# Entry of a transformer-layer kernel on one Trainium2 core: first x tile loaded and split by token blocks, other columns of the first weight pieces in two parts, six x buffers instead of four

## Chip, cores and metric

The kernel runs on one core of a Trainium2 chip. The metric is the device time of one execution in microseconds (us), as the median of several runs. A profiled execution gives, besides, the start and duration of every instruction and every transfer.

## What is computed

One inference step of a decoder layer for 1024 prompt tokens and 64 sample tokens (together 1088 columns, `TOK`), model width 1024. Only the entry matters here:

```python
h = rms_norm(x, attn_norm_g)                  # over the 1024 channels
z = h @ w_in                                  # columns: q | k | v | a | gate
u = a * sigmoid(gate)                         # the convolution's input
# ... depthwise convolution, dilated attention, output projection, SwiGLU FFN
```

The kernel multiplies x by the gain alone and the matrix after it, and brings the factor 1/rms of each token in when it takes the product out of PSUM. So the first matmuls need x times gain, and the sums of squares only later.

## The kernel before

Every fp32 operand is split into a high half (rounded to the fast matmul type) and a low half (the remainder), and each product is three matmuls: high times high, high times low, low times high (`mm3`, lines 448 to 452). For the entry, x lies transposed in eight depth tiles of 128 channels by 1088 tokens (`xT[k]`, k = 0 to 7, 544 KB each).

The first column pair (c = 0: 128 columns of a, 128 of the gate) runs over k outside and over three token blocks inside (`BLOCKS`: 364, 362, 362 columns), two sides each: 18 matmuls for each k, into six PSUM banks (lines 844 to 857). During k = 6 and k = 7 small matmuls on the added squares are put between them (`x_square_sums`, line 824, and `rstd_rows`, line 833). The other three pairs (lines 859 to 866) run block by block over all k. The order on every engine is written out by hand, and engines wait for each other with semaphores.

The way of the entry's data:

- **Weights.** Pieces 0 (side a) and 1 (gate) of 128 x 1024. Their first 128 columns, those for k = 0, are loaded on ScalarE's queue (line 1249, 64 KB each), cut into high half by ScalarE (line 1254) and low half by VectorE (`first_low`, lines 1671 and 1672). The other 896 columns, 448 KB each, come on SP's queue right after x tile 0 (line 515) and are cut after x tile 0 (`high_rest`, line 1238, and line 1679). TensorE waits for all of them in front of k = 1 (lines 845 and 846).
- **x.** SP issues the gains (line 510), tile 0, the two weight rests, tiles 1 to 3 (lines 511 to 515), and then tiles 4 to 7 into the same four buffers `xr`, each when the low half and the square of the tile four before are done (lines 516 to 519). Weight pieces 2 and 3 and eleven small constants follow on SP (lines 520 to 527).
- **ScalarE** (lines 1256 to 1264) makes the high half of tile k, times gain, and then the square of tile k - 1 (line 1246); after tile 0 the two weight rests stand in the square's place.
- **VectorE** (lines 1673 to 1682) makes the low half of tile k (line 1675), after tile 0 the two low rests, and from k = 2 on adds the square of tile k - 1 to the running sum `rb` (`add_x_square`, line 1665; the first square is written straight into it). A square waits until its buffer, one of two, has been added.
- **TensorE** starts with 18 warm-up matmuls of ones (line 821), waits for the low halves of the small weight pieces (line 823), and waits for `x_lo` of the whole tile in front of each k (line 847).

The lines that decide the entry's order on TensorE:

```python
for k in range(KT):
    if k == 1:
        pe.wait_ge(w_lo, 2)
    pe.wait_ge(x_lo, k + 1)
    for g in range(3):
        for side in range(2):
            last = ag(0, g, side, k)
```

Of the kernel before, what the change touches and what calls it, by code (L numbers as in the profile page):

```python
# [5 lines left out]
F32 = mybir.dt.float32  # L6
F32R = mybir.dt.float32r
ALU = mybir.AluOpType
ACT = mybir.ActivationFunctionType
# [3 lines left out]
P = 128  # L13
D = 1024
KT = D // P
SEQ, NB_S, TS = 1024, 8, 8
NS = NB_S * TS
TOK = SEQ + NS
# [15 lines left out]
PC = 1024  # L34
# [13 lines left out]
BLOCKS = [(0, 364), (364, 362), (726, 362)]  # L48
# [160 lines left out]
def hymba_layer(nc, w_stream, w_ffn, xT, kT_c, v_c, cache_k, cache_v, stT, g1, g2, qg, kg, kgcol, cw, cb, lg, lb,  # L209
# [3 lines left out]
    with ExitStack() as ctx:  # L213
# [3 lines left out]
        def sem(name):  # L217
            return ctx.enter_context(nc.semaphore(name))
# [18 lines left out]
        def place(at, name, shape, dt=F32):  # L237

            with ExitStack() as s:
                if at:  # L240
                    s.enter_context(nc.sbuf_tensor(f"below_{name}", [P, at // 4], F32))
                return s.enter_context(nc.sbuf_tensor(name, shape, dt))
# [7 lines left out]
        A0 = W0 + 3 * SLOT  # L250
# [17 lines left out]
        ws3 = place(SK0, "ws3", [P, 3, 2, PC], F32R)  # L268
        ws1 = place(AO0, "ws1", [P, 2, PC], F32R)
        xr = place(B0, "xr", [P, 4, TOK])  # L270
        xq = place(B0 + 4 * ROW, "xq", [P, 2, TOK])
        rb = place(B0 + 6 * ROW, "rb", [P, TOK])
        glu_g = place(A0, "glu_g", [P, 364])
# [97 lines left out]

        g_in, c_in = sem("gain_in"), sem("consts_in")
        x_in = [sem(f"x_in{k}") for k in range(KT)]
        x_hi, x_lo = sem("x_hi"), sem("x_lo")
        xsq, x_ac, x_ss = sem("x_squares"), sem("x_squares_added"), sem("x_square_sums")
        ms_x, rs_x = sem("x_meansq"), sem("x_rstd")
        rb_t, rb_s = sem("rstd_turned"), sem("rstd_rows")
        raw_in = [sem(f"raw_in{i}") for i in range(3)]
        k0_in, k0_hi, k0_lo = [sem("first_k_in0"), sem("first_k_in1")], sem("first_k_hi"), sem("first_k_lo")
        w_hi, w_lo = sem("w_hi"), sem("w_lo")  # L380
        mem_s, zero_s, q_g, t_zero = sem("memsets"), sem("zeroed"), sem("q_gain_scaled"), sem("psum_zeroed")
        ag_mm, ag_ga, ag_sig, ag_aa, ag_u = (sem("ag_mm"), sem("ag_gate"), sem("ag_sigmoid"), sem("ag_a"),
# [46 lines left out]
        def ag_w(n):  # L429

            w = ws1 if n % 4 == 3 else ws3[:, n % 4]
            return w[:, 0, :], w[:, 1, :]

        def raw_of(n):

# [65 lines left out]
        def _(sp):  # L501
# [5 lines left out]
                    sp.wait_ge(w_lo, earlier[-1] + 1)  # L507
                sp.dma_start(dst, w_stream[n]).then_inc(s, 16)

            sp.dma_start(g1s, g1).then_inc(g_in, 16)  # L510
            for k in range(4):
                sp.dma_start(xr[:, k, :], xT[k]).then_inc(x_in[k], 16)
                if k == 0:
                    for n in range(2):
                        sp.dma_start(raw[:, n, P:PC], w_stream[n, :, P:PC]).then_inc(raw_in[n], 16)
            for k in range(4, KT):
                sp.wait_ge(x_lo, k - 3)
                sp.wait_ge(xsq, k - 3)
                sp.dma_start(xr[:, k % 4, :], xT[k]).then_inc(x_in[k], 16)
            for n in range(2, 4):  # L520
                piece(n)
            for dst, src in ((ident[:], ident_d), (g2s, g2), (qgs, qg), (kgs[:], kg),
# [286 lines left out]
        def _(pe):  # L809
# [33 lines left out]

            for k in range(KT):
                if k == 1:
                    pe.wait_ge(w_lo, 2)
                pe.wait_ge(x_lo, k + 1)
                for g in range(3):
                    for side in range(2):
                        last = ag(0, g, side, k)  # L850
                        if side == 1 and k == KT - 1:
                            last.then_inc(ag_mm, 1)
                        part = {(KT - 2, 2, 0): 0, (KT - 2, 2, 1): 3, (KT - 1, 0, 0): 6}.get((k, g, side))
                        if part is not None:
                            x_square_sums(range(part, part + 3))
                    if k == KT - 1:
                        rstd_rows(((), range(0, 8), (8,))[g])
# [372 lines left out]
        def _(act):  # L1230
# [4 lines left out]
                act.wait_ge(s, nth)  # L1235
                act.activation(cut_to(n)[0], src, ACT.Copy).then_inc(w_hi, 1)

            def high_rest(n):

                act.wait_ge(raw_in[n], 16)  # L1240
                act.activation(cut_to(n)[0][:, P:PC], raw[:, n, P:PC], ACT.Copy).then_inc(w_hi, 1)

            def x_square(k):
                if k >= 3:
                    act.wait_ge(x_ac, k - 2)
                act.activation(xq[:, k % 2, :] if k else rb[:], xr[:, k % 4, :], ACT.Square).then_inc(xsq, 1)

            for n in range(2):
                act.dma_start(raw[:, n, 0:P], w_stream[n, :, 0:P]).then_inc(k0_in[n], 16)
# [3 lines left out]
                act.wait_ge(k0_in[n], 16)  # L1253
                act.activation(cut_to(n)[0][:, 0:P], raw[:, n, 0:P], ACT.Copy).then_inc(k0_hi, 1)
            act.wait_ge(g_in, 16)
            for k in range(KT):
                act.wait_ge(x_in[k], 16)
                act.activation(xh[:, k, :], xr[:, k % 4, :], ACT.Copy, scale=g1s[:, k:k + 1]).then_inc(x_hi, 1)  # L1258
                if k == 0:
                    high_rest(0)  # L1260
                    high_rest(1)
                else:
                    x_square(k - 1)
            x_square(KT - 1)
            high(2)
            high(3)
# [371 lines left out]
        def _(dve):  # L1638
# [31 lines left out]

            for n in range(2):
                first_low(n, slice(0, P), k0_hi, k0_lo)
            for k in range(KT):
                dve.wait_ge(x_hi, k + 1)
                dve.scalar_tensor_tensor(out=xl[:, k, :], in0=xr[:, k % 4, :], scalar=g1s[:, k:k + 1],
                                         in1=xh[:, k, :].bitcast(F32), op0=ALU.mult, op1=ALU.subtract).then_inc(x_lo, 1)
                if k == 0:
                    for n in range(2):
                        first_low(n, slice(P, PC), w_hi, w_lo)
                if k >= 2:  # L1680
                    add_x_square(k - 1)
            add_x_square(KT - 1)
# [619 lines left out]
```

## Time and profile before

| | |
|---|---|
| median of 3 runs | 1249.0 us (1248.91 to 1249.51) |
| the profiled execution, its own time | 1249.65 us |
| its span, first to last instruction | 1247.9 us |
| TensorE busy | 1235.0 us |
| VectorE / ScalarE / GpSimd busy | 850.9 / 458.1 / 509.3 us |

In the rows of the trace PE is TensorE's matmuls, PEld its weight loads, DVE VectorE, ACT ScalarE, POOL GpSimd and SP the engine that issues most loads; a "q" behind a name (SPq, ACTq) marks the issue of a transfer. L1258 is line 1258 of the kernel. Times are us from the start of the span. In a timeline the first two numbers are start and duration, and the bracket at the end gives the idle time before the instruction and what ended it. A duration reaches some 0.1 us into the next instruction of the same engine, so the distance of two starts is what one costs in a row. Matmuls overlap more: their starts lie 0.17 us apart, their durations are 0.33.

### The profile page before, as it was taken

The page shows a single profiled execution, that of the slowest core. Times are in us where ns is not written, and L with a number is a line of the kernel's source. Part 1 is how long each engine was busy: PE and PEld are TensorE (multiplying, and loading weights), DVE is VectorE, ACT ScalarE, POOL GpSimd, SP SyncE. Part 2 cuts the span into 40 slices and gives each one's busy share as a digit, 9 for nine tenths or more (in the row PEclk, how much of TensorE's full clock was granted, in tenths as well). Part 3 has the DMA queues.
Part 4 walks back from the last instruction along what each step waited for, and adds up shares of the span by engine and source line. Part 5 has one row for each costly group of instructions (what it writes and reads, how often), then busy time and mean ns, then how long its engine had stood idle before and what let it go on. Part 6 is the DMA issues. An engine that isn't in the chain of part 4 may idle for free.

```text
span 1247.9 us, 26310 instructions
## 1 busy us (share of the span) xinstructions
PE 1235.0 (99%) x9696; PEld 1181.2 (95%) x9696; DVE 850.9 (68%) x1622; ACT 458.1 (37%) x1042; POOL 509.3 (41%) x426
## 2 busy tenths in 40 slices
PE   8999999999999999999999999999999999999999
PEld 8999978888887799999999999999999999999998
DVE  7699898998978755997464646464555464555546
ACT  7212545555455363454231413231323232232320
POOL 0232533332320025446463546454645545545540
PEclk9999999999999999999999999999999999999999
DMA  7225053434337120014343332424151516121213
GB/s 246 81 56 164 28 181 119 130 119 142 111 124 285 35 68 18 1 35 136 102 135 99 94 115 78 152 67 168 46 189 39 197 34 202 34 67 34 67 42 143
DMA packets 60737, 130.47 MB, mean 105 GB/s; under 512 B 15600, under 2 KB 28400, under 8 KB 60144
## 3 DMA queue, kind: packets, MB, share of 16 engines
q1 hardware_dynamic: 55648, 128.90, 31.4%
q10 hardware_dynamic: 5024, 0.68, 0.3%
q8 instruction: 43, 0.70, 0.2%
q14 instruction: 22, 0.18, 0.1%
HBM read 120.09 MB, written 43.28 MB: 131 GB/s over the span
## 4 chain that ended last, share of the span: by engine, by line
PE 94%; DVE 3%; ACT 1%; DMA 1%; issue 1%; SPq 0%; POOL 0%; DVEq 0%
PE ps L450 28%; PE ps L451 27%; PE ps L452 27%; PE ps L946 2%; PE ps L915 1%; PE ps L981 1%; PE ps L988 1%; DVE uc L1654 1%; DMA xr<-in_xT 1%; PE ps L911 1%; PE ps L965 1%; PE ps L925 1%; PE ps L893 1%; PE ps L1029 1%; ACT xh L1258 0%
## 5 line engine op out<-in xcount | busy, mean ns | idle before, releaser
L699 POOL TENSOR_TENSOR ring<-rawf,ring 128x512 fp32r<-128x512 f32 x184 | 244.5, 1349 | 246.3 <-ACT ring L1548 238.7
L2148 DVE TENSOR_TENSOR y<-ps,y 128x362 f32<-128x362 f32 (+1 forms) x264 | 141.1, 536 | 117.5 <-PE ps L452 117.5
L1548 ACT ACTIVATE ring<-rawf 128x512 fp32r<-128x512 f32 x180 | 106.5, 624 | 267.1 <-PE ps L452 175.2
L1654 DVE SCALAR_TENSOR_TENSOR uc<-uc,small 128x1024 f32<-128x1024 f32 x240 | 192.8, 863 | 0.3
L450 PE MATMUL ps<-ah,ring 128*128 128x364 f32 (+1 forms) x528 | 172.6, 327 | 0.0
L451 PE MATMUL ps<-al,ring 128*128 128x364 f32 (+1 forms) x528 | 172.4, 327 | 0.0
L452 PE MATMUL ps<-ah,ring 128*128 128x364 f32 (+1 forms) x528 | 172.1, 326 | 0.0
L451 PE MATMUL ps<-ml_a,ring 128*128 128x272 f32 x384 | 110.9, 289 | 0.0
L452 PE MATMUL ps<-mh_a,ring 128*128 128x272 f32 x384 | 110.7, 288 | 0.0
L451 PE MATMUL ps<-ml_c,ring 128*128 128x272 f32 x384 | 110.6, 288 | 0.0
L452 PE MATMUL ps<-mh_c,ring 128*128 128x272 f32 x384 | 110.6, 288 | 0.0
L450 PE MATMUL ps<-mh_c,ring 128*128 128x272 f32 x384 | 110.5, 288 | 0.0
L450 PE MATMUL ps<-mh_a,ring 128*128 128x272 f32 x384 | 110.3, 287 | 0.0
L2129 DVE TENSOR_TENSOR tA<-ps,tA 128x272 f32<-128x272 f32 x80 | 34.3, 438 | 110.6 <-PE ps L452 110.6
L450 PE MATMUL ps<-wq,xh 128*128 128x384 f32 x288 | 101.0, 351 | 0.2 <-DVE wq L1775 0.2
L451 PEld LDWEIGHTS ps<-al,ring 128*128 128x128 f32 x528 | 99.3, 188 | 0.0
L450 PEld LDWEIGHTS ps<-ah,ring 128*128 128x128 f32 x528 | 99.2, 188 | 0.0
L452 PEld LDWEIGHTS ps<-ah,ring 128*128 128x128 f32 x528 | 99.1, 188 | 0.0
L452 PE MATMUL ps<-wq,xl 128*128 128x384 f32 x288 | 96.8, 336 | 0.0
L451 PE MATMUL ps<-wq,xh 128*128 128x384 f32 x288 | 96.8, 336 | 0.0
L736 POOL TENSOR_TENSOR small<-small 128x4 f32<-128x4 f32 x29 | 32.9, 1136 | 150.5 <-DVE small L1731 150.5
L2086 DVE TENSOR_TENSOR al<-sg,ah 128x272 fp32r<-128x272 f32 x88 | 77.8, 928 | 0.2
(230 smaller groups left out, 3257.2 us busy)
## 6 DMA issues: line engine op xcount, KB each, us to landing
rawf<-in_w_ffn SPq DMA_DIRECT2D x132, 256.0 KB, 2.8
raw<-in_w_stream SPq DMA_DIRECT2D x26, 512.0 KB, 4.8
skt<-in_kT_c SPq DMA_DIRECT2D x32, 384.0 KB, 5.2
sv<-in_v_c SPq DMA_DIRECT2D x32, 384.0 KB, 5.7
xr<-in_xT SPq DMA_DIRECT2D x8, 544.0 KB, 5.8
out_yT<-y SPq DMA_DIRECT2D x7, 544.0 KB, 2.7
y<-in_xT SPq DMA_DIRECT2D x1, 3264.0 KB, 15.1
out_nv_p<-vn SPq DMA_DIRECT2D x32, 64.0 KB, 1.7
```

Source lines behind the costliest of these rows:

```text
L450: e.matmul(out, wh, mh_, start=first, stop=False)
L451: e.matmul(out, wh, ml_, start=False, stop=False)
L452: return e.matmul(out, wl, mh_, start=False, stop=last)
L699: pool.tensor_tensor(ring[:, slot, 1, :], src, ring[:, slot, 0, :].bitcast(F32), ALU.subtract).then_inc(fw_lo, 1)
L736: pool.tensor_tensor(r, r, neg_half.broadcast_to([P, 4]), ALU.pow).then_inc(z_rs, 1)
L893: pe.transpose(turned(j), zrows(z)[:, cols], ident[:]).then_inc(z_tr, 1)
L946: last = pe.transpose(bank(4 + h, P, c * P)[0:w, :], tb[:, n % 2, h * HW + c0:h * HW + c0 + w], ident[:])
L1548: act.activation(ring[:, slot_of(j), 0, :], rawf[:, r, :], ACT.Copy).then_inc(fw_hi, 1)
L1654: dve.scalar_tensor_tensor(out=dst, in0=src, scalar=w, in1=dst, op0=ALU.mult, op1=ALU.add).then_inc(s, 1)
L2086: dve.tensor_tensor(act_cols(al, f, th, sub), sg(f, th, sub), act_cols(ah, f, th, sub).bitcast(F32), ALU.subtract).then_inc(gu_lo, 1)
L2129: dve.tensor_tensor(out, a, b, ALU.subtract if name == "C21" else ALU.add).then_inc(s_c, 1)
L2148: dve.tensor_tensor(y[:, oc, b0:b0 + bn], bank(banks[m % len(banks)], bn), y[:, oc, b0:b0 + bn], ALU.add).then_inc(dn_y, 1)
```

## The change

Tile 0 of x is loaded in three pieces, one for each token block, each with a semaphore of its own, and its high and low halves are made and waited for by block; the first piece is SP's first issue, ahead of the gains. The 896 other columns of weight pieces 0 and 1 come in two parts: 384 columns (those for k = 1 to 3), issued ahead of x tile 1 and cut right after tile 0, and 512 columns (k = 4 to 7), issued behind tile 1 and cut behind its high half on ScalarE, ahead of the square of tile 0, and behind its low half on VectorE. TensorE waits for the first part in front of k = 1 and for the second in front of k = 4. Tiles 4 and 5 have buffers of their own (`xr2`), so that only tiles 6 and 7 wait for a buffer, those of tiles 0 and 1. `x_lo` and `x_hi` count three for tile 0, which `x_done` takes into account.

```diff
+        xr2 = place(A0 + 4416, "xr2", [P, 2, TOK])
...
+        def x_raw(k):
+            return xr2[:, k - 4, :] if k in (4, 5) else xr[:, k % 4 if k < 4 else k - 6, :]
+        def x_done(k):
+            return k + len(BLOCKS)
...
-            sp.dma_start(g1s, g1).then_inc(g_in, 16)
-            for k in range(4):
-                sp.dma_start(xr[:, k, :], xT[k]).then_inc(x_in[k], 16)
-                if k == 0:
-                    for n in range(2):
-                        sp.dma_start(raw[:, n, P:PC], w_stream[n, :, P:PC]).then_inc(raw_in[n], 16)
-            for k in range(4, KT):
-                sp.wait_ge(x_lo, k - 3)
-                sp.wait_ge(xsq, k - 3)
-                sp.dma_start(xr[:, k % 4, :], xT[k]).then_inc(x_in[k], 16)
+            for g, (b0, bn) in enumerate(BLOCKS):
+                sp.dma_start(xr[:, 0, b0:b0 + bn], xT[0, :, b0:b0 + bn]).then_inc(x0_in[g], 16)
+                if g == 0:
+                    sp.dma_start(g1s, g1).then_inc(g_in, 16)
+            for n in range(2):
+                sp.dma_start(raw[:, n, P:4 * P], w_stream[n, :, P:4 * P]).then_inc(k1_in[n], 16)
+            sp.dma_start(x_raw(1), xT[1]).then_inc(x_in[1], 16)
+            for n in range(2):
+                sp.dma_start(raw[:, n, 4 * P:PC], w_stream[n, :, 4 * P:PC]).then_inc(raw_in[n], 16)
+            for k in range(2, 6):
+                sp.dma_start(x_raw(k), xT[k]).then_inc(x_in[k], 16)
+            for k in range(6, KT):
+                sp.wait_ge(x_lo, x_done(k - 6))
+                sp.wait_ge(xsq, k - 5)
+                sp.dma_start(x_raw(k), xT[k]).then_inc(x_in[k], 16)
...
                 if k == 1:
+                    pe.wait_ge(k1_lo, 2)
+                if k == 4:
                     pe.wait_ge(w_lo, 2)
-                pe.wait_ge(x_lo, k + 1)
                 for g in range(3):
+                    pe.wait_ge(x_lo, x_done(k) if k else g + 1)
                     for side in range(2):
...
-            for k in range(KT):
+            for g, (b0, bn) in enumerate(BLOCKS):
+                act.wait_ge(x0_in[g], 16)
+                act.activation(xh[:, 0, b0:b0 + bn], xr[:, 0, b0:b0 + bn], ACT.Copy,
+                               scale=g1s[:, 0:1]).then_inc(x_hi, 1)
+            for n in range(2):
+                high_part(n, slice(P, 4 * P), k1_in[n], k1_hi)
+            for k in range(1, KT):
                 act.wait_ge(x_in[k], 16)
-                act.activation(xh[:, k, :], xr[:, k % 4, :], ACT.Copy, scale=g1s[:, k:k + 1]).then_inc(x_hi, 1)
-                if k == 0:
-                    high_rest(0)
-                    high_rest(1)
-                else:
-                    x_square(k - 1)
+                act.activation(xh[:, k, :], x_raw(k), ACT.Copy, scale=g1s[:, k:k + 1]).then_inc(x_hi, 1)
+                if k == 1:
+                    for n in range(2):
+                        high_part(n, slice(4 * P, PC), raw_in[n], w_hi)
+                x_square(k - 1)
...
+            for g, (b0, bn) in enumerate(BLOCKS):
+                dve.wait_ge(x_hi, g + 1)
+                dve.scalar_tensor_tensor(out=xl[:, 0, b0:b0 + bn], in0=xr[:, 0, b0:b0 + bn], scalar=g1s[:, 0:1],
+                                         in1=xh[:, 0, b0:b0 + bn].bitcast(F32), op0=ALU.mult,
+                                         op1=ALU.subtract).then_inc(x_lo, 1)
+            for n in range(2):
+                first_low(n, slice(P, 4 * P), k1_hi, k1_lo)
+            for k in range(1, KT):
+                dve.wait_ge(x_hi, x_done(k))
...
-                if k == 0:
+                if k == 1:
                     for n in range(2):
-                        first_low(n, slice(P, PC), w_hi, w_lo)
+                        first_low(n, slice(4 * P, PC), w_hi, w_lo)
                 if k >= 2:
                     add_x_square(k - 1)
```

Here `high_part(n, cols, arrived, done_s)` takes the place of `high_rest`: the same copy for the columns it is given.

## Rows read from the trace of the kernel before

**Rows 1.** The page: busy time of TensorE, and the chain that ended last by engine.
```profile
PE 1235.0 (99%) x9696; PEld 1181.2 (95%) x9696; DVE 850.9 (68%) x1622; ACT 458.1 (37%) x1042; POOL 509.3 (41%) x426
...
PE 94%; DVE 3%; ACT 1%; DMA 1%; issue 1%; SPq 0%; POOL 0%; DVEq 0%
```

**Rows 2.** Waits of TensorE, whole span: who for whom, us in total, times, longest.
```profile
PE ps L450 <- DVE xl L1675: 2.2, 2, 1.9
...
PE ps L911 <- DVE small L1753: 1.3, 1, 1.3
```

**Rows 3.** Timeline of TensorE, 0 to 45 us.
```profile
1.10 5.66 PE L821 MATMUL ps<-ones_c 128*128 128x128 f32 x36 [1.10 <-POOL uc L671]
8.66 0.40 PE L450 MATMUL ps<-xh,ws 128*128 128x364 f32 x1 [1.90 <-DVE xl L1675]
...
12.14 0.41 PE L450 MATMUL ps<-xh,ws 128*128 128x364 f32 x1 [0.30 <-DVE xl L1675]
...
15.16 0.33 PE L450 MATMUL ps<-xh,ws 128*128 128x364 f32 x1
...
29.87 0.83 PE L829 MATMUL ps<-ones_c,rb 128*128 128x1 f32 x6 [0.15 <-DVE rb L1669]
...
36.96 0.40 PE L450 MATMUL ps<-xh,ws 128*128 128x364 f32 x1 [0.35 <-DVE glu_a L1706]
```

**Rows 4.** Timeline of ScalarE, 0 to 45 us.
```profile
5.72 0.31 ACT L1254 ACTIVATE ws<-raw 128x128 fp32r<-128x128 f32 x1 [2.35 <-DMA raw<-in_w_stream]
5.94 1.19 ACT L1258 ACTIVATE xh<-xr,small 128x1088 fp32r<-128x1088 f32 x1
...
9.40 1.21 ACT L1258 ACTIVATE xh<-xr,small 128x1088 fp32r<-128x1088 f32 x1 [0.43 <-DMA xr<-in_xT]
10.51 1.09 ACT L1246 ACTIVATE rb<-xr 128x1088 f32<-128x1088 f32 x1
11.51 1.19 ACT L1258 ACTIVATE xh<-xr,small 128x1088 fp32r<-128x1088 f32 x1
```

**Rows 5.** Timeline of VectorE, 0 to 45 us.
```profile
12.73 1.35 DVE L1675 SCALAR_TENSOR_TENSOR xl<-xr,small,xh 128x1088 fp32r<-128x1088 f32 x1 [0.74 <-ACT xh L1258]
...
15.20 1.35 DVE L1675 SCALAR_TENSOR_TENSOR xl<-xr,small,xh 128x1088 fp32r<-128x1088 f32 x1
...
25.86 1.35 DVE L1675 SCALAR_TENSOR_TENSOR xl<-xr,small,xh 128x1088 fp32r<-128x1088 f32 x1 [0.72 <-ACT xh L1258]
27.13 2.68 DVE L1669 TENSOR_TENSOR rb<-rb,xq 128x1088 f32<-128x1088 f32 x2
```

**Rows 6.** Groups by line and shape, 0 to 32 us: busy us, mean ns.
```profile
L1241 ACT ACTIVATE ws<-raw 128x896 fp32r<-128x896 f32 x2 | 1.9, 942 | 0.1
...
L1254 ACT ACTIVATE ws<-raw 128x128 fp32r<-128x128 f32 x2 | 0.6, 300 | 2.4 <-DMA raw<-in_w_stream 2.4
```

**Rows 7.** Transfers: KB, us from issue to landing; last, tile 1 in the chain.
```profile
raw<-in_w_stream ACTq DMA_DIRECT2D x1, 64.0 KB, 2.1
...
raw<-in_w_stream ACTq DMA_DIRECT2D x1, 64.0 KB, 4.5
...
xr<-in_xT SPq DMA_DIRECT2D x1, 544.0 KB, 4.3
...
2.61 6.77 DMA xr<-in_xT
```

**Rows 8.** Timeline of SP's queue, 0 to 4.2 us.
```profile
0.74 0.40 SPq L510 DMA_DIRECT2D small<-in_g  x1
1.20 0.41 SPq L512 DMA_DIRECT2D xr<-in_xT  x1
```

**Rows 9.** Windows: stretch, length, busy PE, PEld, DVE, ACT, POOL; clock, DMA share, GB/s.
```profile
2.25:3.25 1.00, 1.00 (x7) 1.00 (x6) 0.00 (x0) 0.99 (x3) 0.00 (x0) 1.00 0.82 117
...
7.00:10.50 3.50, 1.84 (x11) 1.87 (x12) 3.34 (x3) 3.02 (x4) 0.00 (x0) 1.00 1.03 420
...
1125.00:1150.00 25.00, 25.00 (x184) 25.00 (x183) 11.07 (x20) 6.39 (x13) 13.53 (x11) 1.00 0.13 42
```

More of the change, by code:

```diff
@@ L373, in hymba_layer @@
         x_in = [sem(f"x_in{k}") for k in range(KT)]
+        x0_in = [x_in[0], sem("x_in0_block1"), sem("x_in0_block2")]
         x_hi, x_lo = sem("x_hi"), sem("x_lo")
@@ L379, in hymba_layer @@
         k0_in, k0_hi, k0_lo = [sem("first_k_in0"), sem("first_k_in1")], sem("first_k_hi"), sem("first_k_lo")
+        k1_in, k1_hi, k1_lo = [sem("next_k_in0"), sem("next_k_in1")], sem("next_k_hi"), sem("next_k_lo")
         w_hi, w_lo = sem("w_hi"), sem("w_lo")
@@ L1236, in high, with high_part @@
                 act.activation(cut_to(n)[0], src, ACT.Copy).then_inc(w_hi, 1)
-            def high_rest(n):
-                act.wait_ge(raw_in[n], 16)
-                act.activation(cut_to(n)[0][:, P:PC], raw[:, n, P:PC], ACT.Copy).then_inc(w_hi, 1)
+            def high_part(n, cols, arrived, done_s):
+                act.wait_ge(arrived, 16)
+                act.activation(cut_to(n)[0][:, cols], raw[:, n, cols], ACT.Copy).then_inc(done_s, 1)
             def x_square(k):
@@ L1245, in x_square @@
                     act.wait_ge(x_ac, k - 2)
-                act.activation(xq[:, k % 2, :] if k else rb[:], xr[:, k % 4, :], ACT.Square).then_inc(xsq, 1)
+                act.activation(xq[:, k % 2, :] if k else rb[:], x_raw(k), ACT.Square).then_inc(xsq, 1)
             for n in range(2):
@@ L1672, in _ @@
                 first_low(n, slice(0, P), k0_hi, k0_lo)
-            for k in range(KT):
-                dve.wait_ge(x_hi, k + 1)
-                dve.scalar_tensor_tensor(out=xl[:, k, :], in0=xr[:, k % 4, :], scalar=g1s[:, k:k + 1],
+            for g, (b0, bn) in enumerate(BLOCKS):
[7 more added lines that the diff above has]
+                dve.wait_ge(x_hi, x_done(k))
+                dve.scalar_tensor_tensor(out=xl[:, k, :], in0=x_raw(k), scalar=g1s[:, k:k + 1],
                                          in1=xh[:, k, :].bitcast(F32), op0=ALU.mult, op1=ALU.subtract).then_inc(x_lo, 1)
-                if k == 0:
+                if k == 1:
                     for n in range(2):
-                        first_low(n, slice(P, PC), w_hi, w_lo)
+                        first_low(n, slice(4 * P, PC), w_hi, w_lo)
                 if k >= 2:
```

## The prediction

> **What bounds the kernel now.** I read the parts on busy time and on the chain that ended last first [rows 1]: TensorE is busy for 1235.0 of 1247.9 us, and 94% of the chain is its matmuls. So a change at the entry pays only if TensorE's stream of matmuls starts earlier and keeps the lead until the entry is over. Next, who TensorE waited for [rows 2]: 2.2 us for the low half of x (two waits, the longest entry); later ones end with compute work, as 1.3 us at line 911. The timeline of TensorE [rows 3] places them. The warm-up matmuls of line 821 run from 1.10 to 6.76 us; the first real matmul starts at 8.66; the second depth tile (k = 1) starts at 12.14 after a wait of 0.30; k = 2 starts at 15.16 without one; and from there it runs on until the sums of squares at 29.87 (0.15 of waiting). At 36.96 it has waited 0.35 for the first gated block and turns to the second column pair. The granted clock is 1.00 (2.4 GHz) in each stretch read [rows 9], so no term of the sum is a change of clock.
>
> Then what feeds those starts. ScalarE [rows 4] waits 2.35 us for the second small weight piece, which arrives at 5.70, though it was issued at 1.20 and is only 64 KB: it took 4.5 us where its twin took 2.1 [rows 7]. Beside it ran the first x tile of 544 KB, 4.3 us from its issue at 1.20 to 5.5 [rows 7, 8]; the two shared the DMA engines. The high half of x tile 0 then takes ScalarE from 5.94 to 7.13, the low half VectorE 1.35 more, and 0.15 later TensorE starts. For k = 1 ScalarE waits until 9.40, because x tile 1, issued at 2.61, landed 6.77 later, at 9.38 [rows 4, 7], behind two weight rests of 448 KB. From k = 2 on VectorE sets the pace [rows 5]: a low half and an addition of squares begin every 2.47 us (12.73 to 15.20).
>
> **The change, part by part.** *Start of k = 0.* Tile 0 in three pieces of 364, 362 and 362 columns: block 0 is SP's first issue (0.74 instead of 1.20 [rows 8]). The high half of a third: the costs of a copy are 300 ns for 128 columns and 942 for 896 [rows 6], so 0.83 ns a column; 364 columns are about 0.5 us, and 0.6 on VectorE, where a whole tile takes 1.35 [rows 5]. The second weight piece now shares the engines with 182 KB instead of 544 KB. Its landing is bounded by its twin's 2.1 us (3.3) and by today's 5.70; I take 4.6, the middle, because the lull described below should remain. Then 4.6 + 0.2 (its high half) + 0.5 + 0.6 + 0.15 is 6.1, before the warm-up is over: TensorE starts at about 6.7, 1.95 us earlier. At the late bound it is 5.7 + 1.45 = 7.15, 1.5 earlier. The thirds of ScalarE (0.5) come faster than TensorE eats a block (six matmuls, 1.0 us), so blocks 1 and 2 are hidden. Three more waits on TensorE cost nothing while that cover holds.
>
> *Start of k = 1.* This is the term that decides. Call L the landing of x tile 1. Ahead of it the 896 KB of weight rests shrink to 384 KB (two parts of 384 columns); 512 KB less at the 420 GB/s of 7 to 10.5 us [rows 9] is 1.25 us. The stream also starts 0.46 earlier, since SP's first issue is already x; SP issues one transfer per 0.46 us, so tile 1 is issued at 3.5 and is not late for a place it gets near 6.5. Against that, 928 KB (tile 0 and the two parts) come in rows of about 1.5 KB instead of 3.6 to 4.4 KB. No row shows such transfers back to back; the nearest, transfers of 2 KB rows late in the kernel, moved 42 GB/s at a share of 0.13, that is 320 GB/s at a full share, against 420 / 1.03 = 408 [rows 9]: by it 928 KB would cost 0.6 to 0.7 us more, by the rows at full rate 0. I take 0.2, nearer to the second, as this stretch is dense like that of 7 to 10.5 us. L = 9.38 - 1.25 - 0.46 + 0.2 = 7.85. Bounds: with 0.7 and without the earlier start, 8.8; without the lull at the start of the stream, where 117 instead of about 400 GB/s were moved in 2.25 to 3.25 [rows 9] and 0.7 us went by, 6.9.
>
> The Trainium skill, "DMA: Bandwidth & Descriptors", section "Bandwidth", speaks against the split: it wants transfers of 1 MiB or more, and gives 341 GB/s for 1 MB and 138 for 64 KB (GpSimd's path). By those figures the 950 kB would need 2.8 to 6.9 us instead of 2.3, an estimate, and L would be 8.2 to 12.2. The trace does not bear it out for this queue: transfers of 448 and 544 KB, back to back, moved 420 GB/s.
>
> *From L to the sums.* ScalarE after L: high half of tile 1, 1.11 to the next start (9.40 to 10.51); two new rests of 512 columns, 0.52 each (0.30 + 384 x 0.83 ns, less the 0.1 that one overlaps the next); the square of tile 0, 1.00 (10.51 to 11.51); high half of tile 2, 1.19 [rows 4, 6]. With 0.06 of signalling the low half of tile 2 begins at L + 4.4. Before, the rests ran in ScalarE's wait for tile 1 at no cost; now 1.04 us of them stand on this path. Tile 2 (L + 2.7 by its place in the queue) and the rests (L + 0.7, L + 1.3) land before their turn. VectorE then needs five pairs of 2.47 and 3.95 for the last three instructions (25.86 to 29.81), 16.3 us [rows 5]; its 0.72 us wait before tile 7 goes, since tiles 4 and 5 need no buffer freed and tile 7 is issued near 13 instead of 18. So the sums can start at L + 20.75. Today they start at 29.87: the gain there is 9.1 - L, that is 1.3 us at L = 7.85 (0.3 at 8.8, 2.2 at 6.9). TensorE itself would be ready at 28.3, 0.3 earlier. So of the 1.95 us at the start some 0.7 goes back in front of k = 1 (ready at L + 2.76 = 10.6, k = 0 done at 9.9), 0.1 before k = 2, and the longer wait at the sums takes the rest, less the 0.30 that is gone.
>
> *The other edits.* VectorE's low parts are four instructions instead of two; they lie between low halves 1 and 2, where it waits for ScalarE (0.74 us today [rows 5], about 1.9 then, from 10.4 to 12.25), so at nothing. The wait for all weights moves from k = 1 to k = 4, near 19.8, some 8 us after they are ready. SP moves the loads of weight pieces 2 and 3 and of the constants up with tile 7; their consumers (ScalarE after the last square, TensorE after the sums) are later anyway. What follows the sums hangs on TensorE's order and moves with it.
>
> **The rivals.** (1) *The lull at the start of the stream does not come with small packets*: L is about 6.9 and the floor is the warm-up. TensorE's work from the first matmul to the sums is 29.87 - 8.66 - 0.45 = 20.76 us, so from 6.7 it cannot reach them before 27.46: at most 2.4 us gained, 2.2 at L = 6.9, 1246.8. For it: 64 KB in 512-byte rows took 2.1 us in the same stretch. Against: the first packets of a stream, whatever their size, may be what is slow.
>
> (2) *Small transfers are slow and tile 1 comes late.* From L = 9.1 on the change loses, because the rests now stand behind tile 1 on ScalarE: at L = 10, 0.9 us, 1249.9. Even needs 1.25 us more than my sum, 3.7 instead of 2.45 us for the 928 KB, which is 256 GB/s. The rule of the Trainium skill, "DMA: Bandwidth & Descriptors", section "Bandwidth", would give this by the lower half of its figures, an estimate. For it: six transfers stand ahead of tile 1 where four did. Against: the 320 GB/s of lone 256 KB transfers [rows 9].
>
> (3) *The lead is lost later*, in a wait that does not move with the entry: 1249.0. Against: the later waits of TensorE end with compute work [rows 2], which follows the entry.
>
> **How the numbers follow.** The profiled execution took 1249.65 us, 1.78 beyond its span; less 1.3 it would be 1248.35. It lies 0.65 above the median of 1249.0, so I predict 1247.7. Chances: forecast (gain 0.6 to 1.75) 0.63, rival 1 (1.75 to 2.4) 0.14, rival 2 with L from 8.5 on 0.13 (half of it slower than before), rival 3 0.06, anything else 0.04. The range, 1246.9 to 1248.9, takes in the forecast, most of rival 1 and the milder part of rival 2. A measurement of this kernel tells about 0.2% (2.5 us) from no change; even the floor of 2.4 us is inside that. So faster by over 0.2% 0.05, within 0.2% 0.91, slower by over 0.2% 0.04.
>
> **What would show it.** Right: first matmul near 6.7, a wait of 0.5 to 1 us before k = 1, tile 1 at 7.4 to 8.5, no wait on VectorE before tile 7, sums at 28.1 to 29.3 and the first matmul of the second column pair as much earlier as the sums. Wrong, by step: second weight piece after 5.7 (start); tile 1 outside 6.9 to 8.8 (rate of small transfers); sums not at L + 20.75 (the chain through ScalarE and VectorE); lead at 36.96 not found in the span (rival 3).

## The result, and the profile after

| | before | after |
|---|---|---|
| median of 21 runs each, same chip | 1249.04 us (1248.68 to 1251.22) | 1251.70 us (1249.80 to 1253.05) |
| ratio after / before, 95% interval | | 1.0015 (1.0009 to 1.0021) |
| the profiled execution, its time / span | 1249.65 / 1247.87 | 1249.80 / 1247.93 |

The change makes the kernel slower, by about 0.15%. The ratio is that of the means, which lie 1.9 us apart; the medians lie 2.7 apart, because the times of each kernel come in two groups, as is shown below, and the two medians seem to fall into different ones. The profiled execution of the changed kernel is the fastest of its 21, and it is no faster than the one of before; so two things are to be explained: why the earlier start brings nothing even there, and why most executions are 1 to 3 us slower still.

The page of the changed kernel: TensorE is busy for 1.3 us more than before, the same 99% [rows 1].

```profile
PE 1236.3 (99%) x9696; PEld 1182.6 (95%) x9696; DVE 854.7 (68%) x1626; ACT 458.6 (37%) x1046; POOL 503.3 (40%) x426
```

TensorE's timeline of the changed kernel, the rows that answer to [rows 3]:

```profile
1.10 7.11 PE L837 MATMUL ps<-ones_c 128*128 128x128 f32 x36 [1.10 <-POOL uc L687]
7.96 0.41 PE L461 MATMUL ps<-xh,ws 128*128 128x364 f32 x1
...
12.06 0.41 PE L461 MATMUL ps<-xh,ws 128*128 128x364 f32 x1 [0.85 <-DVE xl L1705]
...
30.02 0.83 PE L845 MATMUL ps<-ones_c,rb 128*128 128x1 f32 x6 [0.21 <-DVE rb L1692]
...
37.11 0.41 PE L461 MATMUL ps<-xh,ws 128*128 128x364 f32 x1 [0.35 <-DVE glu_a L1736]
```

The first real matmul stands at 7.96 instead of 8.66, with nothing between it and the warm-up. But k = 1 starts at 12.06 against 12.14, after a wait of 0.85 instead of 0.30, and the sums of squares start at 30.02, 0.15 later than before. The lead is gone in front of k = 1. The cause is on ScalarE and in the loads. ScalarE's timeline (answers to [rows 4]), then the step of the chain that ended last in which tile 1 lands, then the transfers of the first 10 us with their times to landing (answers to [rows 7]):

```profile
4.12 0.58 ACT L1276 ACTIVATE xh<-xr,small 128x364 fp32r<-128x364 f32 x1
5.60 1.08 ACT L1276 ACTIVATE xh<-xr,small 128x362 fp32r<-128x362 f32 x2 [0.90 <-DMA xr<-in_xT]
6.59 1.03 ACT L1259 ACTIVATE ws<-raw 128x384 fp32r<-128x384 f32 x2
9.32 1.21 ACT L1282 ACTIVATE xh<-xr,small 128x1088 fp32r<-128x1088 f32 x1 [1.70 <-DMA xr<-in_xT]
10.44 1.13 ACT L1259 ACTIVATE ws<-raw 128x512 fp32r<-128x512 f32 x2
11.48 1.10 ACT L1264 ACTIVATE rb<-xr 128x1088 f32<-128x1088 f32 x1
12.48 1.19 ACT L1282 ACTIVATE xh<-xr,small 128x1088 fp32r<-128x1088 f32 x1
```

```profile
3.56 5.74 DMA xr<-in_xT
```

```profile
raw<-in_w_stream SPq DMA_DIRECT2D x2, 192.0 KB, 4.0
xr<-in_xT SPq DMA_DIRECT2D x2, 181.0 KB, 3.9
xr<-in_xT SPq DMA_DIRECT2D x1, 182.0 KB, 2.7
```

ScalarE stands idle for 1.70 us until tile 1 is there at 9.30 (3.56 + 5.74), where it had landed at 9.38 before, although 512 KB less stand ahead of it. Blocks 1 and 2 of tile 0 took 3.9 us each for 181 KB; the whole tile of 544 KB had taken 4.3 [rows 7]. The windows (columns as in [rows 9]) show how the stream ran:

```profile
2.25:3.25 1.00, 1.00 (x7) 1.00 (x6) 0.00 (x0) 0.92 (x2) 0.00 (x0) 1.00 1.00 277
3.00:5.00 2.00, 2.00 (x11) 2.00 (x11) 0.84 (x3) 1.28 (x4) 0.00 (x0) 1.00 0.88 171
5.00:7.50 2.50, 2.50 (x16) 2.50 (x16) 1.60 (x4) 1.90 (x4) 0.00 (x0) 1.00 0.98 345
7.00:10.50 3.50, 3.50 (x26) 3.50 (x25) 1.27 (x3) 1.80 (x4) 0.00 (x0) 1.00 0.96 348
```

The first row is the stretch in which the kernel before had its lull (117 GB/s); here 277 move, and the low rate comes after it: 171 GB/s in 3.0 to 5.0 us, where blocks 1 and 2 are under way, then 345 around the weight parts, and 348 even in 7.0 to 10.5, where before moved 420 [rows 9]. What all transfers had moved by 9.0 us, shortly before tile 1 landed, first in the kernel before, then in the changed one:

```profile
DMA packets 1069, 2.43 MB, mean 270 GB/s; under 512 B 240, under 2 KB 496, under 8 KB 1069
DMA packets 1448, 1.94 MB, mean 215 GB/s; under 512 B 282, under 2 KB 1178, under 8 KB 1448
```

The split took 512 KB, 0.52 MB, from ahead of tile 1, and by then the stream had moved 0.49 MB less. That is why tile 1 is no earlier. Last, VectorE (answers to [rows 5]): the low halves of tiles 1, 2, 3 and 7, and the last additions.

```profile
10.56 1.35 DVE L1705 SCALAR_TENSOR_TENSOR xl<-xr,small,xh 128x1088 fp32r<-128x1088 f32 x1 [2.29 <-ACT xh L1282]
...
13.70 1.35 DVE L1705 SCALAR_TENSOR_TENSOR xl<-xr,small,xh 128x1088 fp32r<-128x1088 f32 x1 [0.58 <-ACT xh L1282]
...
16.17 1.35 DVE L1705 SCALAR_TENSOR_TENSOR xl<-xr,small,xh 128x1088 fp32r<-128x1088 f32 x1
...
26.03 1.34 DVE L1705 SCALAR_TENSOR_TENSOR xl<-xr,small,xh 128x1088 fp32r<-128x1088 f32 x1
27.29 2.68 DVE L1692 TENSOR_TENSOR rb<-rb,xq 128x1088 f32<-128x1088 f32 x2
```

The low half of tile 2 begins at 13.70, 1.0 later than before, the two new rests (10.44) having gone ahead of it on ScalarE; the pace of 2.47 us (13.70 to 16.17) is the old one, and the wait before tile 7 is gone.

### The profile page after: what moved, and what is told of

It reads as the page before. It is cut to its first block, busy times and chain, and to the rows that moved or that the text cites. A ratio compares the mean times of both kernels' runs of the same rounds, so it can differ in the third digit from the quotient of the medians.

```text
span 1247.9 us, 26321 instructions
## 1 busy us (share of the span) xinstructions
PE 1236.3 (99%) x9696; PEld 1182.6 (95%) x9696; DVE 854.7 (68%) x1626; ACT 458.6 (37%) x1046; POOL 503.3 (40%) x426
## 4 chain that ended last, share of the span: by engine, by line
PE 94%; DVE 3%; issue 1%; ACT 1%; DMA 0%; SPq 0%; POOL 0%; DVEq 0%
PE ps L461 28%; PE ps L462 27%; PE ps L463 27%; PE ps L964 2%; PE ps L933 1%; PE ps L999 1%; PE ps L1006 1%; DVE uc L1677 1%; PE ps L929 1%; PE ps L983 1%; PE ps L943 1%; PE ps L911 1%; DVE rb L1692 1%; PE ps L1047 1%; DMA xr<-in_xT 0%
```

## The experiments

Theory 1: tile 1's landing L sets the start of k = 1 and of the sums, and L is no earlier because loads in rows of about 1.5 KB run slowly. Theory 2: TensorE's clock costs something on top, as the earlier first matmul makes the wait in front of k = 1 longer. Rival 1b: the number of transfers issued early slows the queue. In the table, "tile 1" is the start of its high half on ScalarE, 0.02 us after the landing (in c1 ScalarE was busy until 0.55 after it); this column and the sums come from one trace of each kernel, the last two from all its executions, with the mean granted clock of each. Kernels of one letter were measured on one chip, with the kernel before beside them. That one, over 99 executions, has a mean clock of 1.000 in 56; the median of those is 1249.16 (1248.99 beside a, 1249.16 beside b, 1249.51 beside c, so times of different letters compare only to some 0.5 us), of the others 1250.27.

| kernel | tile 1 | sums | median us | mean clock 1.000: executions, median us |
|---|---|---|---|---|
| before, again (a2) | 9.12 | 29.28 | 1249.50 | 8 of 10, 1249.43 |
| changed, first 21 runs | 9.32 | 30.02 | 1251.70 | 7 of 21, 1250.10 |
| changed, again (a1) | 9.89 | 30.60 | 1251.59 | 3 of 10, 1250.27 |
| filled wait (a3) | 9.72 | 30.43 | 1251.31 | 6 of 10, 1250.68 |
| tile 0 whole (a4) | 8.96 | 29.67 | 1250.03 | 8 of 10, 1249.89 |
| six buffers alone (b1) | 9.26 | 29.52 | 1248.92 | 8 of 10, 1248.91 |
| four buffers (b2) | 10.38 | 31.08 | 1251.22 | 6 of 10, 1250.60 |
| weights whole (b3) | 10.30 | 32.08 | 1251.63 | 3 of 8, 1251.22 |
| x first, all whole (b4) | 9.66 | 29.82 | 1250.08 | 6 of 10, 1249.62 |
| two depths (c1) | 7.49 | 28.60 | 1248.41 | 6 of 11, 1248.35 |
| gains first (c2) | 8.97 | 29.13 | 1249.54 | 7 of 11, 1248.92 |
| long warm-up (c3) | 10.02 | 30.84 | 1250.60 | 9 of 11, 1250.60 |

In the ten traces with a mean clock of 1.000, from c1's to b2's, the sums start anywhere from 28.60 to 31.08 us, and from there to the end of the span it takes 1217.7 to 1218.4 us in each. So what is won or lost up to the sums is won or lost in all, to within 0.7 us.

**The two kernels once more (a1, a2).**

> The changed kernel once more, nothing altered. Two theories of where its time goes. Theory 1 (transfers): x tile 1 lands at about 9.3 us in every execution, no earlier than before, so the sums start near 30.0 us and the time is within 0.5 us of the kernel before. Theory 2 (clock): on top of that TensorE's granted clock falls to 1.2 GHz in some executions at the entry; then the list of runs shows a mean clock under 1.000 with each time above 1251 us, and 1.000 with each time under 1250.6 us. By theory 1 alone the mean clock and the time are unrelated and tile 1 lands later where the time is longer.

> The kernel before, nothing altered. Theory 2 (clock) expects a mean clock of 1.000 in nearly all executions and about 1249.0 us. By theory 1 (transfers) its clock is as often under 1.000 as that of the changed kernel.

Tile 1 came at 9.87 in a1's trace, and the sums 20.73 us after it. The times follow the clock as theory 2 says: of 31 executions of the changed kernel (with the first 21), 10 have a mean clock of 1.000, all at 1250.65 us or less, and the median of the others is 1251.9. The kernel before was under 1.000 in 43 of 99; it is not free of it, which was not expected. And at 1.000 it is still faster, 1249.16 against 1250.12. So neither theory accounts for the whole by itself. a1's trace shows one such stretch, in windows before and in it:

```profile
30.00:33.80 3.80, 3.59 (x28) 3.30 (x27) 0.55 (x2) 1.03 (x1) 3.02 (x2) 1.00 0.00 0
33.80:37.30 3.50, 3.50 (x14) 3.42 (x14) 1.31 (x4) 0.21 (x1) 1.66 (x1) 0.51 0.60 219
```

The granted clock is 0.51 there (1.2 GHz), right after the sums of squares, and TensorE gets 14 matmuls done where d2 below, at 1.00, has 28.

**The wait in front of k = 1 filled (a3).**

```diff
                 if k == 1:
+                    for _ in range(8):
+                        pe.matmul(bank(7, P), ones_c[:], ones_c[:], start=True, stop=True)
                     pe.wait_ge(k1_lo, 2)
```

> The changed kernel with eight more matmuls of ones (as in the warm-up) between k = 0 and the wait in front of k = 1; they stand in TensorE's wait for tile 1. Theory 2 (the clock falls because TensorE stands idle in front of k = 1) expects mean clock 1.000 in all executions and 1249 to 1250.2 us. Theory 1 (transfers alone) expects no change against the changed kernel, about 1251 us, or 0.3 more where the added work outlasts the wait.

Six of ten executions at 1.000 instead of one in three: between the two theories, and the median, 1251.31, stays in theory 1's. It settles little; the wait was not filled either (0.76 us were left, tile 1 being late).

```profile
12.46 0.41 PE L461 MATMUL ps<-xh,ws 128*128 128x364 f32 x1 [0.76 <-DVE xl L1707]
```

**Tile 0 in one transfer (a4).**

```diff
-            for g, (b0, bn) in enumerate(BLOCKS):
-                sp.dma_start(xr[:, 0, b0:b0 + bn], xT[0, :, b0:b0 + bn]).then_inc(x0_in[g], 16)
-                if g == 0:
-                    sp.dma_start(g1s, g1).then_inc(g_in, 16)
+            sp.dma_start(xr[:, 0, :], xT[0]).then_inc(x_in[0], 16)
+            sp.dma_start(g1s, g1).then_inc(g_in, 16)
...
```

> The changed kernel with x tile 0 loaded in one transfer of 544 KB (its high and low halves are still made by block), ahead of the gains. Theory 1 (three small transfers at the start of the stream run slowly) expects tile 1 to land about 1 us earlier, at 8.3 us, the sums about 1 us earlier than 30.0, and the time about 1 us below the changed kernel. A rival, that it is the two weight parts of 192 KB that run slowly, or the first microseconds of any stream, expects tile 1 at 9.0 to 9.3 still. The first matmul should start later than in the changed kernel by the time that the whole tile takes, near 7.2 to 7.8 us.

Tile 1 came 0.4 to 0.9 earlier than in the two traces above, the sums as much, and the median fell by 1.6 us, to 1250.03. So the three small loads cost, though less in L than the 1 us expected. The first matmul came at 8.04, later than the 7.2 to 7.8 expected, when the warm-up was over. Tile 1's high half and the sums:

```profile
8.96 1.20 ACT L1279 ACTIVATE xh<-xr,small 128x1088 fp32r<-128x1088 f32 x1 [0.70 <-DMA xr<-in_xT]
...
29.67 0.83 PE L842 MATMUL ps<-ones_c,rb 128*128 128x1 f32 x6 [0.31 <-DVE rb L1689]
```

**Buffers (b1, b2).** b1 is the kernel before with six buffers alone; b2 the changed kernel with four:

```diff
-            return xr2[:, k - 4, :] if k in (4, 5) else xr[:, k % 4 if k < 4 else k - 6, :]
+            return xr[:, k % 4, :]
...
-            for k in range(2, 6):
+            for k in range(2, 4):
...
```

> The kernel before with the six x buffers alone (loads in its own order and sizes). Theory 1 (loads in rows of 1.5 KB run slowly): tile 1 still lands at 9.1 to 9.4 us, tile 7 well ahead of its turn, so the sums start at 29.2 to 29.4 us in every execution, about 1249.0 us, 0 to 0.3 below the kernel before. Rival 1b (it is the number of transfers issued early that slows the queue, tiles 4 and 5 among them): tile 1 lands at 9.8 or later and the sums start after 29.8.

> The changed kernel with four x buffers as before, so that tiles 4 and 5 are not issued early. Rival 1b (number of transfers issued early): tile 1 lands near 8 to 8.5 us and the sums start 1 us earlier than in the changed kernel, at 28.8 to 29.3. Theory 1 (small rows): tile 1 lands at 9.3 to 9.9 as in the changed kernel, the sums start at that landing + 20.7 us or later, about 1251 us.

Rival 1b falls on both sides: with tiles 4 and 5 issued early, b1 has tile 1 at 9.24 as before (and nearly the times of before, 1248.92 against 1249.18 beside it, a difference inside the interval of 0.9988 to 1.0007); without them, b2 has the latest tile 1 of all, and the longest wait behind it but b3's. b1's row first:

```profile
9.26 1.21 ACT L1263 ACTIVATE xh<-xr,small 128x1088 fp32r<-128x1088 f32 x1 [0.41 <-DMA xr<-in_xT]
...
10.38 1.20 ACT L1281 ACTIVATE xh<-xr,small 128x1088 fp32r<-128x1088 f32 x1 [2.76 <-DMA xr<-in_xT]
...
13.11 0.41 PE L460 MATMUL ps<-xh,ws 128*128 128x364 f32 x1 [2.67 <-DVE xl L1704]
```

**Weights whole, with tile 0 by blocks (b3) and whole (b4).** The two parts become one of 896 columns ahead of tile 1, cut behind tile 0; b4 takes a4's loads of tile 0 besides.

```diff
-                sp.dma_start(raw[:, n, P:4 * P], w_stream[n, :, P:4 * P]).then_inc(k1_in[n], 16)
+                sp.dma_start(raw[:, n, P:PC], w_stream[n, :, P:PC]).then_inc(raw_in[n], 16)
             sp.dma_start(x_raw(1), xT[1]).then_inc(x_in[1], 16)
-            for n in range(2):
-                sp.dma_start(raw[:, n, 4 * P:PC], w_stream[n, :, 4 * P:PC]).then_inc(raw_in[n], 16)
...
```

> The changed kernel with the 896 other columns of the two weight pieces in one part each, loaded ahead of tile 1 and cut ahead of its high half, as before; tile 0 by blocks and six buffers stay. Theory 1 with the new rests as a term of the path: tile 1 lands later than in the changed kernel (10 to 10.8 us, since the larger parts are ahead of it and the three small blocks still run slowly), but the sums start only 19.7 us after it instead of 20.7, so at 29.7 to 30.5. If the order of the rests on ScalarE were no term of the path, the sums would start 20.7 us after the landing, near 31.

> The kernel of the run with whole weight parts, with tile 0 loaded in one transfer as SP's first issue; so what is left of the change is the order of tile 0 and the gains, the halves of tile 0 by block, and six buffers. Theory 1: no load in rows under 3.5 KB, so the stream gains the 0.46 us of its earlier issue, tile 1 lands at 8.6 to 9.0, ScalarE is ready for it near 9.0, the sums start at about 28.7 to 29.0 and the time is 0.2 to 0.6 us below the kernel before: 1248.5 to 1248.9. Rival 1b (transfers issued early): tile 1 after 9.4, no gain.

b4 was not as expected: tile 1 at 9.63, not 8.6 to 9.0, and 0.9 us slower than the kernel before beside it. With whole transfers throughout, issuing tile 0 0.46 us earlier brought L no gain. Its sums start 20.2 us after the landing (29.82 - 9.63), not 19.7: without the rests on ScalarE's path TensorE itself is the limit, 2.77 us from the landing to k = 1 (12.40) and 17.4 of matmuls from there. b3 against b4, the blocks alone: tile 1 0.65 later, 1.6 us more at a clock of 1.000 (three executions of b3). b3's trace gives theory 2 its plainest row: TensorE starts at 6.55, waits 3.24 us, and then runs at a granted clock of 0.72 and 0.71 in the next two windows; its sums come at 32.08, where 10.28 + 20.2 would be 30.5. The rows are b4's, then b3's.

```profile
9.66 1.21 ACT L1274 ACTIVATE xh<-xr,small 128x1088 fp32r<-128x1088 f32 x1 [0.43 <-DMA xr<-in_xT]
12.40 0.41 PE L459 MATMUL ps<-xh,ws 128*128 128x364 f32 x1 [1.26 <-DVE xl L1694]
29.82 0.72 PE L839 MATMUL ps<-ones_c,rb 128*128 128x1 f32 x6
...
13.03 0.40 PE L460 MATMUL ps<-xh,ws 128*128 128x364 f32 x1 [3.24 <-DVE xl L1697]
...
13.00:16.00 3.00, 2.97 (x13) 3.00 (x14) 2.37 (x2) 3.00 (x4) 0.00 (x0) 0.72 1.01 363
16.00:19.00 3.00, 3.00 (x15) 3.00 (x15) 3.00 (x4) 3.00 (x4) 0.00 (x0) 0.71 0.77 256
```

**Tile 1 really early (c1).** Gains first, tile 0 whole with its halves by block, six buffers; ScalarE's queue brings 256 columns of the first pieces, and tile 1 goes ahead of the rests, which ScalarE cuts behind tile 1's high half and the square of tile 0. Against c2 below, in part:

```diff
-            for n in range(2):
-                sp.dma_start(raw[:, n, P:PC], w_stream[n, :, P:PC]).then_inc(raw_in[n], 16)
             sp.dma_start(x_raw(1), xT[1]).then_inc(x_in[1], 16)
+            for n in range(2):
+                sp.dma_start(raw[:, n, 2 * P:PC], w_stream[n, :, 2 * P:PC]).then_inc(raw_in[n], 16)
...
-                act.dma_start(raw[:, n, 0:P], w_stream[n, :, 0:P]).then_inc(k0_in[n], 16)
+                act.dma_start(raw[:, n, 0:2 * P], w_stream[n, :, 0:2 * P]).then_inc(k0_in[n], 16)
...
```

> The gains first and tile 0 whole, its halves by block, six buffers; ScalarE's queue brings 256 instead of 128 columns of the first two weight pieces (k = 0 and 1, rows of 1 KB), and tile 1 is issued right after tile 0, ahead of the other 768 columns. Theory (tile 1's landing L decides: k = 1 starts 2.77 us after it and the sums 20.2 us after it, until TensorE itself, 20.8 us from the first matmul to the sums, is the limit): 896 KB less ahead of tile 1 and 128 KB more beside tile 0, so L is 7.3 to 7.8 us, no wait in front of k = 1, first matmul 7.9 to 8.6, sums 28.7 to 29.4, and the time 0.2 to 0.7 us below the kernel with six buffers alone, 1248.2 to 1248.7. If some other queue effect rules, L stays above 8.5 and the time is that of the kernel before or more.

Tile 1 is there at 6.94, earlier than expected and before ScalarE can take it (7.49); the wait in front of k = 1 is gone, k = 2 waits 0.20, and the sums start at 28.60. The median is 1248.41 against 1249.54 of before beside it, 1.1 us less; the ratio, 0.9995 (0.9986 to 1.0004), doesn't tell it from no change by itself. At a mean clock of 1.000 it is 1248.35 against 1249.51. It is the lowest median of all kernels here.

```profile
7.49 1.19 ACT L1272 ACTIVATE xh<-xr,small 128x1088 fp32r<-128x1088 f32 x1
...
13.77 0.40 PE L459 MATMUL ps<-xh,ws 128*128 128x364 f32 x1 [0.20 <-DVE xl L1693]
28.60 0.83 PE L839 MATMUL ps<-ones_c,rb 128*128 128x1 f32 x6 [0.25 <-DVE rb L1682]
```

**Gains first (c2)**, b4 with one pair of lines exchanged:

```diff
-            sp.dma_start(xr[:, 0, :], xT[0]).then_inc(x_in[0], 16)
             sp.dma_start(g1s, g1).then_inc(g_in, 16)
+            sp.dma_start(xr[:, 0, :], xT[0]).then_inc(x_in[0], 16)
```

> The kernel with tile 0 whole as SP's first issue, with the one change that the gains are SP's first issue again and tile 0 the second. Theory A (the earlier issue of tile 0 itself brings nothing, as the transfers behind it lag the more): tile 1 lands at 9.1 to 9.4 us as in the kernel before, sums 29.3 to 29.6, time 1248.8 to 1249.2. Theory B (the landing of tile 1 only scatters by half a microsecond between executions, whatever the order): 9.6 or later is as likely, and the times do not differ from those of the other order, about 1250.0.

Tile 1 is back at 8.95 and the time at a clock of 1.000 is 1248.92, 0.7 under b4's, though the median of all eleven, 1249.54, is that of before beside it. This speaks for theory A: tile 0 ahead of the gains costs. A landing from one trace alone would not settle it, as kernels with c2's order have tile 1 anywhere from 8.95 to 9.37 (c2, b1 and three traces of before). The rates do. In 5.5 to 9.0 us the six traces with the gains first moved 405 to 419 GB/s, the two with whole tile 0 first, a4 and b4, 370 and 369. The same windows set the blocks apart: in 3.0 to 5.0 us the eight traces with tile 0 by blocks moved 171 to 238 GB/s, the eight with it whole 314 to 359. And by 9.0 us the seven with blocks and weight parts had moved 1.85 to 1.96 MB, b3, with blocks but whole weights, 2.12, and the eight with tile 0 whole 2.33 to 2.54; so behind the blocks the smaller weight parts cost something too. c2 against b1 says that making tile 0's halves by block changes little by itself (at a clock of 1.000, 0.6 and 0.2 us under the kernel before beside each), though c2's k = 1 waits 1.37 us; the earlier start is handed back there. The rows of 5.5 to 9.0 us are b4's, then c2's:

```profile
5.50:9.00 3.50, 3.50 (x25) 3.50 (x23) 3.04 (x6) 3.34 (x6) 0.00 (x0) 1.00 0.96 369
5.50:9.00 3.50, 3.46 (x26) 3.30 (x25) 2.72 (x5) 3.46 (x7) 0.00 (x0) 1.00 1.02 418
...
8.97 1.21 ACT L1274 ACTIVATE xh<-xr,small 128x1088 fp32r<-128x1088 f32 x1
...
11.71 0.41 PE L459 MATMUL ps<-xh,ws 128*128 128x364 f32 x1 [1.37 <-DVE xl L1694]
```

**A longer warm-up (c3).**

```diff
-            for _ in range(18):
+            for _ in range(30):
```

> The changed kernel with 30 warm-up matmuls instead of 18, so that k = 0 starts at 9.4 to 10.6 us and ends about when tile 1 is ready. Theory 1 (tile 1's landing sets the sums): an earlier or later first matmul does not move the sums, 30.0 to 30.6 us, and executions with a mean clock of 1.000 take 1250.1 to 1250.7 as in the changed kernel. Theory 2 (the wait in front of k = 1, made longer by the early first matmul, is what lets the clock fall more often): at least 7 in 10 executions have a mean clock of 1.000, where the changed kernel has 1 in 3, and the median is 1250.7 or less. If the clock falls for another reason, about 2 in 3 executions stay under 1.000 and the median stays at 1251.6.

TensorE's real work now begins at 10.33, 2.4 us later than in the changed kernel's first trace, and the median falls by 1 us, to 1250.60. Nine of eleven executions have a clock of 1.000, where the changed kernel has 10 of 31, as theory 2 expected. Those nine take as long as the changed kernel at that clock, or a little more (sums at 30.84): theory 1. But both the wait in front of k = 1 and the one in front of the sums are gone, so it doesn't say which of them costs the clock, nor whether the longer warm-up keeps the clock up by itself.

```profile
1.10 9.47 PE L837 MATMUL ps<-ones_c 128*128 128x128 f32 x60 [1.10 <-POOL uc L687]
```

**Where the clock falls (d1, d2, d3).**

> The changed kernel, nothing altered, for one more trace of where its clock falls. Theory 2a (the wait in front of k = 1 is what costs the clock): a stretch at 1.2 GHz that begins at 10 to 20 us where that wait is over 2 us. Theory 2b (the sums of squares and what stands around them): a stretch that begins at 30 to 38 us. If the entry is not the cause: the only stretches at 1.2 GHz begin near 160 us, as in traces of the other kernels.

> The same as the run before it: the changed kernel, for where its clock falls. 2a: a stretch at 1.2 GHz that begins at 10 to 20 us; 2b: at 30 to 38 us; otherwise near 160 us alone. The sums start 20.7 us after the landing of tile 1 where no such stretch lies before them, and 1.2 to 1.8 us later than that where 2a holds.

> The kernel before, nothing altered, beside the two. By 2a its stretches at 1.2 GHz, if any, begin at 30 us or later, since its wait in front of k = 1 is 0.2 to 0.4 us. By 2b it may show one at 30 to 38 us as well.

Three answers in three traces. d2: the clock is down in 13 to 16 us (0.50; 0.88 in the window before it, 0.97 in the one behind), right behind a wait of 1.89 in front of k = 1, and the sums come at 31.54, 1.0 later than 20.73 after the landing (2a; the price is a little under the 1.2 expected). d1: the entry ran at full clock, and it fell at 416 us, among small attention matmuls behind a wait of 1.39 us. So a mean clock under 1.000 isn't always the entry's doing. d3, the kernel before: none (sums at 29.28). With a1's at 33.8 (2b), the changed kernel loses its clock at both places; which weighs more, these few traces can't say. d2's rows:

```profile
12.57 0.47 PE L461 MATMUL ps<-xh,ws 128*128 128x364 f32 x1 [1.89 <-DVE xl L1705]
...
13.00:16.00 3.00, 3.00 (x12) 3.00 (x11) 2.42 (x4) 3.00 (x4) 0.00 (x0) 0.50 0.99 380
...
33.80:37.30 3.50, 3.50 (x28) 3.48 (x27) 0.57 (x4) 0.83 (x3) 1.62 (x1) 1.00 0.64 195
```

Traces of b3, c2 and c3 have a stretch at half clock between 161 and 168 us as well, long past the entry.

## Why the prediction was wrong

Forecast were 1247.7 us (1246.9 to 1248.9); measured were 1251.7.

- **Start of k = 0: the mechanism right, the time 1.3 us off, and worth nothing.** The second weight piece landed at 3.9 (4.6 taken), and TensorE went from the warm-up to k = 0 without a wait. That it did so at 7.96 instead of 6.7 is the warm-up's, which the sum took as fixed: it took 7.11 us instead of 5.66. Windows of half a microsecond show 4 or 5 of its matmuls first and 7 later, and the pace rises at 7.0 us here and at 4.0 in the trace of before. I read this as the rise of the clock; the granted clock of these first windows is 1.00 throughout, so no row shows it directly.
- **L: the step that failed.** 7.85 was forecast (its terms add to 7.87), with 6.9 to 8.8 as bounds; the four traces of the changed kernel have 9.30, 9.87, 9.41 and 9.81, and 10.00 with the long warm-up. The sum took 512 KB off the stream and kept its rate of 420 GB/s; the stream lost as much in rate, and had moved 0.5 MB less by 9.0 us. By terms: the small rows were given 0.2 us; a4 against the traces with blocks shows 0.4 to 0.9 for tile 0 alone, b3 against b4 0.65, and the stream moved 171 GB/s in 3 to 5 us (171 to 238 in all traces with blocks), under the 320 that I had taken as the bad end from lone transfers. The earlier issue was given 0.46 us of gain; c2 against b4 shows a loss, 0.7 by these two traces and 0.3 by the latest of the kernels in c2's order. The 512 KB less was given 1.25; a4 against b4 shows 0.7. Each of these but the rates rests on single traces, and L scatters by half a microsecond between traces of one kernel. I had read the lull in 2.25 to 3.25 us as paid once, at the start of the stream; with the blocks a longer stretch of low rate came after it.
- **The start that the gain was counted from.** The trace of before had tile 1 at 9.38 and the sums at 29.87; two others have it at 9.10 and 8.99 and the sums at 29.28. So the changed kernel's tile 1 is not as early as before but some 0.5 later, and even L = 7.85 would have won 0.7 against those two, not 1.3.
- **From L to the sums: right.** L + 20.75 was forecast; the traces of the changed kernel that held the clock up to there have 20.72 to 20.73, and a4 and b2 the same. Taking the rests off this path gives back 0.5 and not 1.04 (b4: 20.2), since TensorE is close behind.
- **The weight parts in two** are therefore no gain in all: 0.7 in L, 0.5 handed back on the path, and a4 takes 1249.89 at a clock of 1.000, b4 1249.62.
- **The other edits.** VectorE's wait before tile 7 is gone, as forecast, but not by the buffers: two other traces of before (a2, d3) and b2, with four buffers too, don't have it. The profiled execution of before had been late there, and six buffers alone (b1) are worth nothing that the times show.
- **"No term of the sum is a change of clock": wrong.** One trace at a granted clock of 1.00 was taken for all executions. 21 of 31 executions of the changed kernel were under 1.000, 43 of 99 of the kernel before, and their medians lie above the others by 1.8 us here and 1.1 there.
- **The rivals.** Rival 2 came true, with its mechanism and its sign: tile 1 late, the rests standing behind it. Its price at L = 9.3 to 9.9 is a loss of 0.2 to 0.8 by the sum, and 0.7 to 1.3 counted from 29.28; the executions at full clock show 1.0. The clock, which no case had, is the rest. It got 0.13. Of rival 1 the lull's own window did improve (277 GB/s for 117, but 286 in b4 with whole tile 0 as well, so not by the small blocks), and the low rate right behind it took more than that gave. Nor did rival 3: no lead reached the sums, and what the start of the sums was worth in the other kernels was kept to the end.

The prediction set the figures of the Trainium skill, "DMA: Bandwidth & Descriptors", section "Bandwidth", aside: 138 GB/s at 64 KB and 341 at 1 MB, on GpSimd's path. For the 181 KB blocks they were the better guide than the 420 GB/s of the 448 and 544 KB transfers: the 171 to 238 measured in 3 to 5 us lie between the two.

The Trainium skill, "TensorE: Matmul & The Clock Gate", section "Part 1: The HAM clock gate (the "warmup" mystery)", says that the moment at which the clock rises varies from run to run, by some half a microsecond. The traces agree that it varies, but by more: the pace of the warm-up, read as the clock's, rose at 4.0 us in the trace of before and at 7.0 in that of the changed kernel.

What stays open: why a transfer in rows of 1.5 KB, and tile 0 ahead of the gains, hold up the transfers behind them; and which of the two waits of the entry costs the clock more often.

## What to carry to other kernels

An earlier first matmul is worth nothing while the second batch of operands lands when it did: follow the landing of what the second step needs, and move that ahead of what isn't needed yet, in whole large transfers (c1), instead of cutting the first load small. Time that is won in front of a fixed arrival turns into a longer wait there, and a longer wait can cost TensorE its clock besides (d2, b3). One trace at full clock says nothing of that; the spread of the times and the mean clock of each execution do.

## What the runs showed of the hardware

- With a tile loaded in pieces of 181 KB, in rows of 1,448 bytes, the stream moved 171 to 238 GB/s in 3 to 5 us (eight traces), against 314 to 359 with the tile whole, in rows of 4.4 KB (eight traces). The transfers behind were slower too: 267 to 371 GB/s in 5.5 to 9 us, against 405 to 419 with the gains first and whole tiles.
- Issuing a 544 KB transfer 0.46 us earlier, ahead of one of 4 KB, did not bring the next tile earlier: 369 and 370 GB/s in 5.5 to 9 us against 405 to 419, and the tile at 9.63 us (b4) against 8.95 to 9.37 in five traces with the 4 KB first.
- The granted clock fell to half behind waits of 1.89 us (d2) and 3.24 us (b3), but also behind the 0.21 us wait with the small matmuls after it (a1), and not in every execution that had such a wait: b2 had one of 2.67 us and no fall.
